# Depthwise-convolution taps on VectorE: two groups of three chunks in place of three groups of two

## The edit

VectorE's six chunks form two groups of three where they formed three groups of two. A call of `taps(n)` makes n taps for every chunk of the group, so a pw1 unit now holds 9 tap instructions (3 taps for three chunks) where it held 6, and a K/V unit holds 15 (5 for three) where it held 12 (6 for two). The number of tap instructions stays 186. The first group now waits for the gate of chunk 2 in place of chunk 1 (`s_u`), and a tap may start when the same chunk's tap three instructions earlier, no longer two, is done (`s_cv`).

```diff
-GROUPS = ((0, 1), (2, 3), (4, 5))
+GROUPS = ((0, 1, 2), (3, 4, 5))
 UNIT = 2048
 RING = 6
 STASH = 4
 SPLIT = 3
-TAPS_PW1, TAPS_KV = 3, 6
+TAPS_PW1, TAPS_KV = 3, 5
```

## What the kernel has to compute

```python
def conv_module(h, pw1_w, pw1_b, dw_w, dw_b, ln_g, ln_b, pw2_w, pw2_b):
    D = h.shape[-1]                                     # 1024
    a = h @ pw1_w + pw1_b                               # D -> 2D
    u = a[..., :D] * jax.nn.sigmoid(a[..., D:])
    u_pad = jnp.pad(u, ((0, 0), (CONV_WIDTH - 1, 0), (0, 0)))    # CONV_WIDTH = 31
    v = lax.conv_general_dilated(
        u_pad, dw_w[:, None, :], window_strides=(1,), padding="VALID",
        dimension_numbers=("NWC", "WIO", "NWC"), feature_group_count=D) + dw_b
    v = jax.nn.silu(layer_norm(v, ln_g, ln_b))          # over the 1024 channels
    return v @ pw2_w + pw2_b

# in reference(), layer 1
x = x + rms_norm(conv_module(rms_norm(x, mix_pre_g[1]), ...), mix_post_g[1])
y = mem_cross_attention(rms_norm(x, xa_pre_g[1]), mem_n, xa_wq[1], xa_wkv[1], xa_wo[1])
x = x + rms_norm(y, xa_post_g[1])
x = x + rms_norm(moe_swiglu(rms_norm(x, ffn_pre_g[1]), ...), ffn_post_g[1])
```

## Baseline

| what | before |
|---|---|
| time, median of 3 runs (lowest to highest) | 1759.01 us (1756.56 to 1759.42) |
| the profiled execution's own time; its span | 1757.5 us; 1755.8 us |
| busy: TensorE, VectorE, ScalarE | 1625.5 us (93%), 1318.9 us (75%), 1043.0 us (59%) |
| taps of L902: number, total, mean of one | 180, 72.4 us, 476 ns |
| first and last start of a tap of L902 | 454.1 us, 560.2 us |
| granted TensorE clock from 560 to 564 us, and from 566 to 570 us | 1.00, 0.50 |
| granted TensorE clock from 485 to 486 us, and from 487 to 489 us | 1.00, 0.50 |

### Profiler output for the unedited kernel

The page is one execution under the profiler, slowest core; times in us unless marked ns, Lnnn a source line. Parts: engine busy times, 40 slices in busy tenths (PEclk is TensorE's granted clock), DMA queues, the critical chain, the costliest instruction groups (busy, mean ns, idle before and its releaser), DMA issues.

```text
span 1755.8 us, 21904 instructions
## 1 busy us (share of the span) xinstructions
PE 1625.5 (93%) x7964; PEld 1373.9 (78%) x7964; DVE 1318.9 (75%) x1298; ACT 1043.0 (59%) x977; POOL 8.7 (0%) x22
## 2 busy tenths in 40 slices
PE   7688999997998687999999999999999999999996
PEld 7586788886987586888788788788788788788785
DVE  6655455445799555688888888888888888888886
ACT  5444434434445454577677677677677677677674
POOL 0000000000000000000000000000000000000000
PEclk9989999998999899899999999999999999999998
DMA  8532355553532234496898898898898898898892
GB/s 352 179 133 104 133 187 187 191 191 124 201 124 75 102 121 191 168 372 250 313 376 337 312 379 337 314 378 337 327 370 345 315 370 343 321 380 335 312 380 73
DMA packets 63648, 453.86 MB, mean 258 GB/s; under 512 B 7024, under 2 KB 7152, under 8 KB 9456
## 3 DMA queue, kind: packets, MB, share of 16 engines
q1 hardware_dynamic: 62160, 447.98, 67.1%
q0 software_dynamic: 1440, 5.24, 0.9%
HBM read 452.15 MB, written 1.05 MB: 258 GB/s over the span
## 4 chain that ended last, share of the span: by engine, by line
PE 86%; DVE 9%; issue 3%; ACT 1%; DMA 0%; DVEq 0%; ACTq 0%
PE ps L281 79%; DVE buf_b L902 2%; PE ps L1331 2%; PE ps L1236 2%; DVE w_lo L266 2%; PE ps L1148 1%; DVE buf_k L1018 1%; PE ps L1092 1%; PE ps L1163 1%; DVE res L709 1%; ACT w_hi L261 0%; DVE buf_c L704 0%; PE ps L1191 0%; DMA buf_b<-mem 0%; PE ps L1298 0%
## 5 line engine op out<-in xcount | busy, mean ns | idle before, releaser
L266 DVE TENSOR_TENSOR w_lo<-raw,w_hi 128x2048 fp32r<-128x2048 f32 x419 | 959.0, 2291 | 309.2 <-ACT w_hi L261 309.1
L261 ACT ACTIVATE w_hi<-raw 128x2048 fp32r<-128x2048 f32 x419 | 804.2, 1920 | 431.1 <-PE ps L281 429.2
L281 PE MATMUL ps<-w_hi,xt_hi 128*128 128x512 f32 x1744 | 690.5, 396 | 12.7 <-DVE xt_lo L934 5.9
L281 PE MATMUL ps<-w_lo,xt_hi 128*128 128x512 f32 x1744 | 683.0, 392 | 0.0
L281 PE MATMUL ps<-w_hi,xt_lo 128*128 128x512 f32 x1744 | 682.3, 391 | 0.0
L281 PEld LDWEIGHTS ps<-w_hi,xt_hi 128*128 128x128 f32 x1744 | 330.8, 190 | 83.8 <-issue 11.9
L281 PEld LDWEIGHTS ps<-w_lo,xt_hi 128*128 128x128 f32 x1744 | 330.6, 190 | 70.4
L281 PEld LDWEIGHTS ps<-w_hi,xt_lo 128*128 128x128 f32 x1744 | 331.4, 190 | 66.6
L281 PE MATMUL ps<-xt_hi,w_hi 128*128 128x256 f32 x384 | 111.3, 290 | 6.5 <-DVE xt_lo L691 6.5
L281 PE MATMUL ps<-xt_lo,w_hi 128*128 128x256 f32 x384 | 110.2, 287 | 0.0
L281 PE MATMUL ps<-xt_hi,w_lo 128*128 128x256 f32 x384 | 110.0, 287 | 0.0
(11 more groups left out here) (201 smaller groups left out, 1008.7 us busy)
## 6 DMA issues: line engine op xcount, KB each, us to landing
raw<-stream SPq DMA_DIRECT2D x419, 1024.0 KB, 4.8
row<-rows POOLq DMA_DIRECT2D x10, 512.0 KB, 4.6
buf_b<-mem SPq DMA_DIRECT2D x1, 1024.0 KB, 5.8
res<-x SPq DMA_DIRECT2D x1, 1024.0 KB, 17.9
buf_c<-mem SPq DMA_DIRECT2D x1, 1024.0 KB, 5.0
buf_a<-stream SPq DMA_DIRECT2D x1, 1024.0 KB, 6.9
buf_v<-stream SPq DMA_DIRECT2D x1, 1024.0 KB, 10.2
buf_b<-stream SPq DMA_DIRECT2D x1, 1024.0 KB, 4.8
```

Source lines behind the costliest of these rows:

```text
L261: nc.scalar.activation(w_hi[:, r % SPLIT, :], source(u, early), ACT.Copy).then_inc(s_hi, 1)
L266: nc.vector.tensor_tensor(w_lo[:, r % SPLIT, :], source(u, early), w_hi[:, r % SPLIT, :].bitcast(F32), ALU.subtract).then_inc(s_lo, 1)
L281: mm = nc.tensor.matmul(out_ap, lhs, rhs, start=start and i == 0, stop=stop and i == 2)
```

## Timing with the edit

The kernel needs nearly the same time, 0.17% more.

The changed kernel takes 1760.82 us (median of 20 runs, 1759.92 to 1762.66), the kernel before 1758.26 us (20 runs beside them, 1756.56 to 1759.47). The ratio is 1.0017 with a 95% interval of 1.0010 to 1.0024: 2.6 us slower, small but clear of the noise. The profiled execution took 1760.24 us with a span of 1758.5 us. VectorE's total barely changed (1318.4 us busy, 1318.9 before); what changed is where its work stands.

A forecast was written before the change was run, and what follows sets the result against it. It took TensorE as the bound nearly everywhere, shared with VectorE in the convolution. 1.8 us lost at the mean and about 1.5 us regained gave net +0.4 us: 1759.4 us, between 1756.2 and 1763.0 us.

The forecast's parts named there:

- the forecast step of +0.4 us: Whole kernel: net of 1.8 us lost at the mean and about 1.5 us regained over the sums of squares.
- The taps do not get cheaper, a wider group removes no stall: VectorE's taps: twelve dependent ones take 4.83 us, 0.40 us each, the same as L691's independent instructions; only the order changes.
- K starts about 3.3 us later: End of pw1: VectorE falls back 0.4 us a unit plus one uncovered batch, so L691 and K start about 3.3 us later.
- K's longer pause may keep the clock at 0.50 for two or three more microseconds: TensorE at K: a longer half-clock stretch, with nothing restored by the shorter later pause, gives a clearly slower 1764 us.
- V ends about 6.7 us later, the mean moves by 1.8 us: V to the mean: last split ends at 533.5, TensorE wanted it at 526.9; mean moves from 567.2 to 569 us.
- Its own terms (532.04 + 6.7 + 26.9 + 3.9): V to the mean: V about 6.7 us later, then diagonal products and sums (26.9 + 3.9 us) end near 569 us.
- two of VectorE's three splits done by 561 us: VectorE ahead of the mean: taps and two splits done near 561 us, then it waits for TensorE's sums.
- 1.5 us come back over the sums of squares: TensorE's pause there shrinks from 5.9 to about 1.5 us; clock may be 1.00, not 0.50, worth about 1.5 us.
- The rest of the kernel is untouched: Beyond the sums of squares: no change in time was forecast.

## Looking back

### Why the prediction was right in its main line and where it missed

The forecast was 1759.4 us, a gain or loss within 0.2%; measured were 1760.8 us, 0.17% slower. The range held it, yet the forecast step of +0.4 us was only part of the +2.6 us measured. That the time is only 1.4 us off is in part luck: the forecast stood on a median of three runs, 1759.01 us, that lay 0.75 us above the median of twenty, and among the terms that it left out one was a gain (1.1 us over the pw2 product) and the others were losses.

**The main cause.** With 15 tap instructions in place of 12 ahead of each weight split in K and V, the two products that stand between pw1 and the convolution's diagonal products on TensorE, and behind a K that already starts 3 us late, VectorE delivers the low part of V's last unit of weights 2.4 us after TensorE could use it. TensorE pauses, and the granted clock is 0.50 for some 3.4 us behind the pause. With that pause filled by products of zeros, the split exactly as late, the kernel took 1757.54 us, as the kernel before beside it (1757.56 us), where the changed kernel took 2.6 us more than the kernel before. So the measured loss is TensorE clock, in two places that both went when the pause was filled: 1.65 us behind the pause itself, of which 0.9 us were left at the pw2 result, and 1.9 us over the attention's Q product, 75 us later. The late K and the wait itself are paid for by TensorE's pause before the sums of squares, which became shorter.

That needs both halves of the change. Four kernels with groups of three differ only in the tap instructions of a unit, in pw1 and in K/V:

| tap instructions in pw1, in K/V | time |
|---|---|
| 6, 12 (as before) | 1758.03 us |
| 6, 15 | 1758.25 us |
| 9, 12 | 1752.62 us |
| 9, 15 (the changed kernel) | 1760.82 us |

The more taps in K/V cost 0.2 us with K on time and 8.2 us with K late (part of which, as told below, is a matter of when the experts begin). With K on time, 15 taps in place of 12 make V's last unit wait 2.39 us and run at half clock just the same, but they move the mean by only 0.7 us, and TensorE's pause ahead of the sums of squares falls from 5.4 to 1.4 us, which gives 1.6 us back. With K late that pause is 1.4 us with 12 taps already; the wait and the clock then move the mean by 5.0 us, and nothing is left there to give back.

**"The taps do not get cheaper, a wider group removes no stall": right.** Twelve taps take 4.83 us in either grouping. Groups of three with the old number of taps per unit took 1758.03 us, as before; groups of two with the new number took 1761.40 us, as the changed kernel. The Trainium skill says on the page "VectorE: DVE Perf Modes", section "The DRAIN you can't avoid", that leaving out the semaphores between instructions in a row saved nothing; that taps which wait for one another and the independent instructions of L691 stand equally far apart here (0.40 us each) is in line with it.

**"K starts about 3.3 us later": right in mechanism and size.** The memory tokens' low parts (L691), for which K waits, started 3.1 us later (487.03 + 0.70 - 484.64 us, 0.70 us being the difference in start). That lateness alone is harmless: with the pw1 part of the change alone the kernel took 1752.62 us, the fastest of all. What was not said in the forecast is that its two halves work against each other. More taps in pw1 move VectorE's work to where it had idle time; more taps in K/V spend the margin of the splits. The old order had 1.7 us to spare at V's last split (it ended near 525.1 us, and was wanted at 526.9 us).

**"K's longer pause may keep the clock at 0.50 for two or three more microseconds": the clock part came, the loss did not.** The forecast named this as the way to 1764 us, if the shorter pause before the sums gave nothing back as well. TensorE's pause before K grew from 4.5 to 7.2 us and the stretch at 0.50 from 3.4 to 6.8 us (485.8 to 492.7 us). But K started 2.2 us into it, so only 4.6 us of it lie over products, 3.4 us before: an estimated 0.6 us more, half of the difference. The fastest kernel, with the pw1 part alone, has the same long stretch (487.1 to 494.0 us).

**"V ends about 6.7 us later, the mean moves by 1.8 us": the wait was right, the rest failed in size.** V's last split ended at 532.78 + 0.70 = 533.5 us, as forecast, and V's last unit began there. But the diagonal products began 8.7 us later (540.03 + 0.70 - 532.04 us) and the mean came 4.0 us later. The missing term is the clock: V's last unit took 7.2 us in place of 5.4 us until the first diagonal product, 1.8 of the missing 2.0 us. The forecast priced the pause as a wait and thought of the clock only for K's pause and for the sums. Its own terms (532.04 + 6.7 + 26.9 + 3.9) add up to 569.5 us and not to 569, which would have made the mean 0.5 us later. It also had two of VectorE's three splits done by 561 us; all three were done at 562.0 us, which changes nothing, as TensorE came last.

**"1.5 us come back over the sums of squares": right.** TensorE's pause ahead of them fell from 5.9 to 1.4 us, their clock was 1.00, and 1.6 us came back. Filling that pause in the kernel before gave the same 1.6 us there, and nothing at the end (1758.65 us beside 1757.56 us). A further 1.1 us came back over the pw2 product, whose half-clock stretch starts when it did before while the product starts later (from 581.5 us in place of 579.8 us), so less of it is spent on work; this was not forecast.

**"The rest of the kernel is untouched": wrong, by 1.9 us.** Over the attention's Q product the half-clock stretch lasted until about 622 us, before the change until 616 us, though TensorE's pause ahead of it was 8.4 us in both. Four of the eight kernels profiled show the long form, 13.7 us (the changed one, the one with groups of two, the one with the K/V part alone, and the one with the pause before the sums filled), four the short one, 6.8 us. The last of the four has no pause in V, so the long form doesn't need one; it goes with when the pause falls. The eight profiles part cleanly by one distance: in the short form TensorE's first product behind the pause comes 3.5 to 3.9 us after the clock fell (612.93 and 609.43 us before the change), in the long form 4.6 to 4.9 us (613.48 and 608.72 us after it). No run moved that moment alone, so it is a pattern and not a shown cause; and whether one kernel keeps one form in all its executions is not known, as each was profiled once. The sum of the trace is 4.00 - 1.62 - 1.10 + 1.86 = 3.14 us at Q, 3.4 us at the end of the span, against 2.6 us between the medians; the difference lies within the scatter of a single execution, since one and the same kernel ranges over some 3 us (1756.56 to 1759.47 us).

The Trainium skill, "TensorE: Matmul & The Clock Gate", section "HAM oscillation — how this bites in real kernels", tells of a kernel that waits for data between bursts of products and starts each burst throttled, and counts half of the throttled time as lost. By that rule some 3.4 us at half clock behind V's pause would cost an estimated 1.7 us; the trace agrees, as filling the pause gave 1.65 us at the mean.

### What to carry to other kernels

Filler work that an engine does between the operations another engine waits for has a budget for each slot: put more of it where the engine has idle time (pw1 here: with that part alone the kernel took 1752.62 us), and no more than the margin of the next delivery where it has none (K and V here: with both parts it took 1760.82 us). When an order makes TensorE pause, price the pause with the clock that may fall behind it, and ask whether the pause can be filled. A gain of a microsecond or two ahead of a later long pause may be swallowed there, so compare landmarks behind it, and not only the stage that was changed.

### What the runs showed of the hardware that was not expected

- A pause of 2.4 us was enough for a stretch at clock 0.50, the lower of the two levels (1.2 of 2.4 GHz), and it came when TensorE was at work again: the pause was from 530.4 to 532.8 us, the half clock from about 533.6 to 537.0 us. All three kernels with such a pause in V show it. It isn't so for every pause of that length: of seven pauses of 2.45 us at the experts' boundaries, five are followed by such a stretch in the changed kernel and two, those up to 1244.8 and to 1501.0 us, are not.
- Products of zeros that nothing reads held the clock here: ten of them, 2.48 us, kept it at 1.00, and bought 1.65 us at the mean and, with the shorter stretch over Q, about 3 us at the end (1755.4 us of span in place of 1758.5 us).
- The same pause of 8.4 us is followed by a half-clock stretch of 6.8 us, which ends before the Q product is well under way (616 us), or by one of 13.7 us, which reaches 6 us further into it and costs 1.9 us. A shift of a microsecond or two in everything ahead went along with either form.
